# Linear attention's sum of squares: one float32 product against two products of a split square

**Profiler page.** How to read it: one execution, slowest core, us unless ns; L and a number is a source line. 1 busy time by engine, 2 the same in 40 slices (tenths; PEclk the granted TensorE clock), 3 DMA queues, 4 the chain that set the end, 5 groups by cost and what they waited for, 6 DMA issues and landing times. The chain is left out here.

```text
span 2960.8 us, 45548 instructions
## 1 busy us (share of the span) xinstructions
PE 2804.4 (95%) x16302; PEld 2713.0 (92%) x16302; DVE 1688.4 (57%) x2688; ACT 1146.7 (39%) x2035; POOL 387.4 (13%) x569
## 2 busy tenths in 40 slices
PE   7999998999999989959969999999999979999997
PEld 7999997888888878859959999999999979999997
DVE  6111115666666664435567788778877754453443
ACT  6000004444444442134345545454545444343332
POOL 1555001111111012210000001000111100000101
PEclk9999999999999989979979999999999989999999
DMA  6776223333333264452435443544344435444342
GB/s 237 268 260 252 74 83 97 92 94 91 95 98 98 84 231 145 127 205 95 164 138 214 154 172 129 211 159 167 136 166 166 159 118 195 150 151 148 133 146 82
DMA packets 225283, 442.86 MB, mean 150 GB/s; under 512 B 22864, under 2 KB 178832, under 8 KB 211088
## 3 DMA queue, kind: packets, MB, share of 16 engines
q1 hardware_dynamic: 217984, 395.10, 39.1%
q0 software_dynamic: 6336, 46.14, 4.2%
q10 hardware_dynamic: 864, 0.33, 0.0%
HBM read 321.18 MB, written 121.48 MB: 150 GB/s over the span
## 5 line engine op out<-in xcount | busy, mean ns | idle before, releaser
L338 PE MATMUL bank<-x_hi_ffn,pair_hi_ffn 128*128 128x346 f32 (+1 forms) x1848 | 596.2, 323 | 9.6 <-DVE x_lo_ffn L325 5.1
L339 PE MATMUL bank<-x_hi_ffn,pair_lo_ffn 128*128 128x346 f32 (+1 forms) x1848 | 596.0, 322 | 0.0
L340 PE MATMUL bank<-x_lo_ffn,pair_hi_ffn 128*128 128x346 f32 (+1 forms) x1848 | 595.3, 322 | 0.0
L137 PE MATMUL bank<-h_hi_sb,w_hi_sb 128*128 128x416 f32 x1360 | 490.3, 361 | 18.7 <-DVE h_lo_sb L583 12.0
L138 PE MATMUL bank<-h_hi_sb,w_lo_sb 128*128 128x416 f32 x1360 | 477.8, 351 | 0.0
L139 PE MATMUL bank<-h_lo_sb,w_hi_sb 128*128 128x416 f32 x1360 | 477.3, 351 | 0.0
L267 ACT ACTIVATE pair_hi_ffn<-pair_raw 128x512 fp32r<-128x512 f32 x448 | 280.6, 627 | 271.9 <-PE bank L340 271.6
L338 PEld LDWEIGHTS bank<-x_hi_ffn,pair_hi_ffn 128*128 128x128 f32 x1848 | 350.8, 190 | 12.2 <-DVE x_lo_ffn L325 6.3
L271 DVE TENSOR_TENSOR pair_lo_ffn<-pair_raw,pair_hi_ffn 128x512 fp32r<-128x512 f32 x448 | 306.9, 688 | 76.4 <-ACT pair_hi_ffn L267 64.8
L339 PEld LDWEIGHTS bank<-x_hi_ffn,pair_lo_ffn 128*128 128x128 f32 x1848 | 349.6, 189 | 0.0
L340 PEld LDWEIGHTS bank<-x_lo_ffn,pair_hi_ffn 128*128 128x128 f32 x1848 | 349.5, 189 | 0.0
(11 more groups left out here) (291 smaller groups left out, 4266.4 us busy)
## 6 DMA issues: line engine op xcount, KB each, us to landing
pair_raw<-w_ffn_sums SPq DMA_DIRECT2D x64, 1024.0 KB, 6.6
pair_raw<-w_ffn_in SPq DMA_DIRECT2D x64, 768.0 KB, 4.5
z<-z_stage_sb SPq DMA_DIRECT2D x175, 208.0 KB, 1.9
w_raw_out<-w_ffn_out SPq DMA_DIRECT2D x60, 512.0 KB, 3.3
src_raw_out<-act SPq DMA_DIRECT2D x55, 416.0 KB, 4.3
x_pre<-w_ffn_in POOLq DMA_DIRECT2D x22, 1024.0 KB, 5.9
w_ffn_sums<-x_pre POOLq DMA_DIRECT2D x22, 1024.0 KB, 4.2
w_raw_sb<-w_in SPq DMA_DIRECT2D x35, 512.0 KB, 4.0
```

The lines of the kernel that those rows point to most:

```text
L137: pe.matmul(out, w_hi, x_hi, start=first, stop=False)
L338: pe.matmul(out, w_hi, x_hi, start=k == 0 and q < 4, stop=False, skip_group_check=True)
L339: pe.matmul(out, w_lo, x_hi, start=False, stop=False, skip_group_check=True)
L340: last = pe.matmul(out, w_hi, x_lo, start=False, stop=k == 3, skip_group_check=True)
```

**Starting point.**

- time, median of 3 runs: 2957.79 us (2953.25 to 2958.48)
- the profiled execution: 2962.65 us, its span 2960.8 us
- granted TensorE clock, mean over the span: 0.973
- TensorE products, busy: 2804.4 us, 95% of the span
- VectorE busy: 1688.4 us, 57%
- ScalarE busy: 1146.7 us, 39%
- GpSimd busy: 387.4 us, 13%
- 750 to 875 us, within the attention stage: TensorE 124.24 of 125 us busy, VectorE 83.61, ScalarE 55.91, clock 1.00

**Task.**

```python
def rmsnorm(x, w):
    xf = x.astype(jnp.float32)
    y = xf * lax.rsqrt(jnp.mean(xf * xf, axis=-1, keepdims=True) + EPS) * w.astype(jnp.float32)
    return y.astype(x.dtype)
...
    o_a, S_new = gla_recurrence(q_a, k_a, v_a, log_a, S0)
    o_a = rmsnorm(o_a, gla_norm).astype(h.dtype).reshape(B, L, GLA_V) * jax.nn.silu(g_a)
```

**Modification.** The tile of ones and two new tiles, `sq_hi` and `sq_lo`, are float32r. After the square ScalarE copies it to `sq_hi`, which rounds it; VectorE subtracts that from the square into `sq_lo`. TensorE adds up the products of the ones with `sq_hi` and with `sq_lo` in one bank, and waits for `sq_lo` where it waited for the square. The two new tiles take the place in SBUF that the four decay tiles have too.

```diff
--- before.py
+++ after.py
@@ -48,7 +48,7 @@
 
 STEP_SIGNALS = """
     abs_exp abs_ready att_full att_ready b_ready centred ei_ready ek_ready eo_ready eq_ready gate_den gate_exp kd_ready
-    kd_ready_turned kd_turned kt_ready lm_ready log_a_ready log_ms logits_full o_full o_normed o_squared ow0_full pt0_full
+    kd_ready_turned kd_turned kt_ready lm_ready log_a_ready log_ms logits_full o_full o_normed o_squared o_square_high o_square_low ow0_full pt0_full
     pt0_read_a pt0_read_b qez_ready qz_ready rstd_ready shifted sigmoid_ready silu_ready softplus_ready sums_full tail_ready
     u_full v_ready v_turned m0_ready exp0_ready sink0_ready sinkexp0_ready s0_ready max0_ready den0_ready inv0_ready p0_ready
     scores0_full
@@ -705,12 +705,15 @@
         gla = sb("gla_z", [P, 13, P])
         swa = sb("swa_z", [P, 6, P])
         ident, w_up, b_up, g_norm = shared
-        ones = sb("ones_dv", [P, P])
+        ones = sb("ones_dv", [P, P], F32R)
         rel = sb("rel", [P, 2 * WIN])
         minus_sink = sb("minus_sink", [P, 4, 2])
         keep, causal = sb("keep", [P, 2 * P]), sb("causal", [P, P])
         eps, key_scale = sb("eps_dv", [P, 1]), sb("key_scale", [P, P])
-        a1, a2, a3, a4 = (sb(f"decay{i}", [P, 2 * P]) for i in range(4))
+
+        with ExitStack() as early:
+            a1, a2, a3, a4 = (early.enter_context(nc.sbuf_tensor(f"decay{i}_sb", [P, 2 * P], F32)) for i in range(4))
+        sq_hi, sq_lo = sb("square_high", [P, 4 * P], F32R), sb("square_low", [P, 4 * P], F32R)
         e1, e2 = sb("exp_centred", [P, 2 * P]), sb("exp_start", [P, 2 * P])
         qz, qez = sb("q_centred", [P, 2, 2, P]), sb("q_start", [P, 2, 2, P])
         kt, kdz = sb("k_centred", [P, 2, P]), sb("k_end_turned", [P, 2, 2, P])
@@ -799,7 +802,7 @@
         def _(pool):
             for zeroed in (k_win, v_win, qz, qez, kdz, att, state[0]):
                 nc.gpsimd.memset(zeroed[:], 0.0).then_inc(S["zeroed"].sem, 1)
-            nc.gpsimd.memset(ones[:], 1.0).then_inc(S["zeroed"].sem, 1)
+            nc.gpsimd.memset(ones[:].bitcast(F32), 1.0).then_inc(S["zeroed"].sem, 1)
             nc.gpsimd.memset(eps[:], EPS).then_inc(S["zeroed"].sem, 1)
             nc.gpsimd.memset(key_scale[:], HD ** -0.5).then_inc(S["zeroed"].sem, 1)
             pool.wait_ge(S["zeroed"].sem, S["zeroed"].count(10))
@@ -909,6 +912,8 @@
                 if (due := S["gla_out_ready"].count(i)) is not None:
                     act.wait_ge(S["gla_out_ready"].sem, due)
                 nc.scalar.activation(rstd[:].rearrange("p h c -> p (h c)"), b_o[:], ACT.Square).then_inc(S["o_squared"].sem, 1)
+                act.wait_ge(S["o_squared"].sem, S["o_squared"].count(i + 1))
+                copy(sq_hi[:], rstd[:].rearrange("p h c -> p (h c)")).then_inc(S["o_square_high"].sem, 1)
                 act.wait_ge(S["out_gate_in"].sem, S["out_gate_in"].count((i + 1) * 16))
                 nc.scalar.activation(gate_v[:], gla[:, 8:12], ACT.Exp, scale=-1.0).then_inc(S["gate_exp"].sem, 1)
                 evacuate(act, i, pair, slot, 3, b_gemm[1 - slot], N_MIX)
@@ -1047,6 +1052,8 @@
                 maximum(1, i)
                 normalise(1, i)
 
+                dve.wait_ge(S["o_square_high"].sem, S["o_square_high"].count(i + 1))
+                v.tensor_tensor(sq_lo[:], rstd[:].rearrange("p h c -> p (h c)"), sq_hi[:].bitcast(F32), ALU.subtract).then_inc(S["o_square_low"].sem, 1)
                 dve.wait_ge(S["gate_exp"].sem, S["gate_exp"].count(i + 1))
                 v.tensor_scalar(gate_v[:], gate_v[:], 1.0, None, ALU.add).then_inc(S["gate_den"].sem, 1)
                 dve.wait_ge(S["gate_den"].sem, S["gate_den"].count(i + 1))
@@ -1190,8 +1197,9 @@
                                   start=False, stop=(c == 1 and t == 1), skip_group_check=True)
                     last.then_inc(S["o_full" if c else "inter0_done"].sem, 1)
                 gemm(i, pair, slot, 3)
-                pe.wait_ge(S["o_squared"].sem, S["o_squared"].count(i + 1))
-                mm(b_att[:], ones[:], rstd[:].rearrange("p h c -> p (h c)"), start=True, stop=True).then_inc(S["sums_full"].sem, 1)
+                pe.wait_ge(S["o_square_low"].sem, S["o_square_low"].count(i + 1))
+                mm(b_att[:], ones[:], sq_hi[:], start=True, stop=False)
+                mm(b_att[:], ones[:], sq_lo[:], start=False, stop=True).then_inc(S["sums_full"].sem, 1)
                 turn_p(1, i)
                 gemm(i, pair, slot, 4)
                 pe.wait_ge(S["ow0_read"].sem, S["ow0_read"].count(i + 1))
```

**Predicted.** The prediction took TensorE's start-to-start time to bound the attention stage: 0.86 us removed and 0.46 us added leave 0.40 us a step, 6.4 us over sixteen steps, giving 2951.4 us, range 2946.5 to 2956.5 us.

**Effect.** The edit hardly moved the run time (-0.16%).

| | before | after |
|---|---|---|
| time, median of 22 runs each | 2957.85 us (2953.25 to 2960.22, and one of 5382.98) | 2952.36 us (2949.77 to 2959.28) |
| ratio after to before | | 0.9984, 95% interval 0.9977 to 0.9991 |
| the profiled execution, its span | 2962.65, 2960.8 us | 2953.15, 2951.3 us |
| one step of the attention stage | 35.90 us | 35.54 us |

The kernel is 0.16% faster. The ratio is that of the fast runs, so the single run of 5382.98 us does not enter it. The medians differ by 5.5 us; the ratio says 4.7 us, between 2.7 and 6.8. This lies within 0.2%, the band that the prediction called "no change".

A forecast was written before the change was run, and what follows sets the result against it.

The forecast's parts named there:

- no change: Whole kernel: a time within 0.2% of the one before, given a chance of 0.43.
- TensorE bounds the stage: Attention stage's sixteen steps: TensorE's products stand back to back, idle 0.0 us before the summing product, so start-to-start time counts.
- The float32 product takes 0.86 us, each new one 0.23 us, and 0.40 us are saved: Summing product in each attention step: 0.86 us removed, two rounded-type products of 0.23 us added, 0.40 us saved.
- Sixteen steps give 6.4 us: Attention stage: 0.40 us saved in each step makes 6.4 us over sixteen steps.
- Faster by over 0.2%: Whole kernel: 0.22% less time forecast; chances 0.52 for faster, 0.43 for within 0.2%, 0.05 for slower.
- The remaining part of the square is ready 1.8 us before TensorE wants it: Ahead of the sum: remaining part ready near 806.0 us, TensorE wants it at 807.87 us, 1.8 us spare.
- VectorE's later chain fits in its idle time: VectorE's sigmoid chain moves back about 0.75 us, against 0.71 us idle before the next copy, which TensorE reads later.
- The way to a loss: Later silu and clearing of the scores' tile delay TensorE 0.75 us each step: 5.6 us loss, 2963.4 us; slower 0.05.

**Why the prediction was right in its mechanism and a little high in its gain.**

The cause of the outcome is the form of the summing product. One float32 product over 512 columns held TensorE for 0.86 us from start to start; the two float32r products that replace it hold it for 0.47 us. TensorE sets the length of a step, so the step fell from 35.90 to 35.54 us, and sixteen steps give 5.8 us. With the product alone put back to float32, and the copy, the subtraction and the tiles' places kept, a step took 35.90 us again and the kernel's ratio to the one before was 1.0004 (0.9995 to 1.0013). With the copy and the subtraction made and waited for, but only one float32r product issued, a step was shorter again, 35.30 us, so TensorE still set it after the change.

- **TensorE bounds the stage, so what counts is the distance between starts, not the recorded duration: right.** The records said 2 x 0.59 = 1.18 us for the float32 product. Issued once more in each step of the kernel before, it made the step 0.88 us longer (35.90 to 36.78 us).
- **The float32 product takes 0.86 us, each new one 0.23 us, and 0.40 us are saved: right within 0.01 us for the sum itself.** The new pair took 0.47 us, 0.39 us less. With the second of the pair left out a step became 0.24 us shorter still, 35.30 us. The Trainium skill, "FP8 and Floating Point Precision", section "TensorE Precision Notes", says that true FP32 takes four passes through the array. If each float32r product is taken as one pass, an estimate by that rule is two passes against four, a factor of 2; the trace shows 0.86 against 0.47 us, a factor of 1.8, so it agrees roughly.
- **Sixteen steps give 6.4 us: somewhat high.** A step fell by 0.36 us and not by 0.40 us: 5.8 us. Of the 0.04 us that are missing 0.01 us is the pair itself. The projection's products behind the sum took 0.04 us more (from the first of them to the window's output product 4.12 us before and 4.16 us after), and the part of the step ahead of the sum took 0.02 us less. The cause stays open, but two runs narrow it: with the split kept and the product alone put back to float32 these products took 4.12 us again, and with the float32 product issued twice, and no split at all, they took 4.17 us. So their time follows neither the added work on ScalarE and VectorE nor the float32r form. The first of these products and the window's output product in one step, before, after, and with the float32 product twice:

  ```profile
  809.52 0.43 PE L137 MATMUL bank<-h_hi_sb,w_hi_sb 128*128 128x416 f32 x1
  ...
  813.64 1.15 PE L1118 MATMUL bank<-probs_turned_sb,v_window_sb 128*64 128x128 f32 x16
  ```

  ```profile
  806.61 0.43 PE L137 MATMUL bank<-h_hi_sb,w_hi_sb 128*128 128x416 f32 x1
  ...
  810.77 1.15 PE L1125 MATMUL bank<-probs_turned_sb,v_window_sb 128*64 128x128 f32 x16
  ```

  ```profile
  819.58 0.43 PE L137 MATMUL bank<-h_hi_sb,w_hi_sb 128*128 128x416 f32 x1
  ...
  823.75 1.14 PE L1118 MATMUL bank<-probs_turned_sb,v_window_sb 128*64 128x128 f32 x16
  ```

  The whole kernel gained 5.5 us by the medians and 4.7 us by the ratio, whose interval (2.7 to 6.8 us) holds both 5.8 and 6.4 us.
- **Faster by over 0.2% is the likelier side, 0.52 against 0.43: missed narrowly.** The measured gain is 0.16%, with an interval of 0.09% to 0.23%. The forecast of 0.22% lay at the bound, and an error of a tenth in the size of a step's gain carried it across. The predicted 2951.4 us is 1.0 us from the measured 2952.36 us; as the gain itself is known to about 2 us only, that closeness is partly luck.
- **The remaining part of the square is ready 1.8 us before TensorE wants it: right.** It was ready at 803.61 us and the sum began at 805.35 us, 1.74 us later. This margin comes from where the subtraction stands. With the subtraction moved behind the sigmoid's 3.35 us reciprocal, TensorE waited 2.33 us in every step, steps took 38.15 us or 39.70 us, and the kernel was 1.56% slower than before the change.
- **VectorE's later chain fits in its idle time: right in effect, though the idle time was used up.** VectorE's 0.71 us before the copy of the turned probabilities became none. Its idle time ahead of the first operation of the next step was still 46.8 us over fifteen steps, where it had been 52.8 us. TensorE's repeated wait in the stage went from 3.0 to 3.1 us in total.
- **The way to a loss, a delay of 0.75 us handed on to TensorE in each step, did not come about.** The step was the same 35.90 us with or without the added work, as long as the product was float32.

**What to carry to other kernels.**

A float32 product by a matrix that is exact in the rounded type, such as ones, can be cut to two float32r products of the other operand's rounded and remaining parts; here 0.39 us of 0.86 us were saved on 512 columns. How much the two sums differ in value is not shown here. It pays where TensorE sets the time and the split's chain (here 0.63 us on ScalarE, 0.69 us on VectorE) ends before TensorE wants it: put the subtraction ahead of any long operation on its engine. Cost a product by the distance of starts, and measure a small change by the length of a loop's step, which was steady to 0.02 us here behind the first step, while whole executions spread over 9.5 us.

**What the runs showed of the hardware that was not expected.**

With the subtraction behind the reciprocal, the wait of 2.3 us on TensorE in every step did not only cost itself. In every third step TensorE ran slower behind it. In one of them TensorE was idle for 2.34 us until 644.29 us; the granted clock was then 0.66 as a mean of 645 to 650 us, and split products stood 0.35 us apart instead of 0.19 us until about 649.0 us. Such a step took 39.70 us and not 38.15 us, 1.55 us more. In a step of the other kind the same wait left the clock at 1.00. Why it is one step in three stays open. In the kernels before and after, where TensorE had no such wait, steps differed by at most 0.02 us and none was long, but for the first (38.29 and 37.95 us).
